# Two-block transformer forward: raw places of its own, in the way down's tiles, for the last step of the first block's projection

## The chip, the cores and the metric

The kernel runs on one core of one Trainium2 chip. The metric is the time of one execution on the device in microseconds (us); less is better. A core has five engines that run side by side and wait for each other by semaphores: TensorE (PE in the rows) multiplies, VectorE (DVE) and ScalarE (ACT) work on elements, GpSimd (POOL) does small work and issues small loads, SyncE (SP) issues most loads. A DMA is issued by an engine's queue and carried out by 16 DMA engines, which write to the on-chip memory.

## The reference

Two transformer blocks of two layers each, 256 tokens, model width 1024, all in fp32. The change touches the first block:

```python
def first_block(x, mem, emb_ln_g, emb_ln_b, w_in, ...):
    h = layer_norm(x, emb_ln_g, emb_ln_b)
    for l in range(DEPTH):                       # DEPTH = 2
        mix = hybrid_mixer(h, w_in[l], ...)      # z = h @ w_in: queries, keys, values and gate logits
        h = layer_norm(ALPHA * h + mix, ln_g[l, 0], ln_b[l, 0])
        xa = memory_cross_attention(h, mem, mem_wq[l], mem_wkv[l], mem_wo[l])
        h = layer_norm(ALPHA * h + xa, ln_g[l, 1], ln_b[l, 1])
        f = swiglu(h, ...) if l % 2 == 0 else moe_swiglu(h, ...)
        h = layer_norm(ALPHA * h + f, ln_g[l, 2], ln_b[l, 2])
    return h
```

The product `h @ w_in` has 1952 columns of queries, keys and values (the projection) and 3072 columns of gates.

## The kernel before, in words

The work is a list of steps, `PHASES`, in one fixed order. A step multiplies 256 tokens, in two tiles of 128, by 1024 rows x 512 columns of one weight matrix. Each layer of the first block begins with four projection steps, `("in", l)`, called P0 to P3 here (P3 has 416 columns), and six gate steps, `("gate", l)`, called G0 to G5. Within P0 and P1 the tiles come first (P0 tile 0, P1 tile 0, P0 tile 1, P1 tile 1), then P2, P3, G0 and so on, both tiles of one step after the other. A tile of a step is 24 products of 128 x 512 (P3: 128 x 416), since every operand is cut into a high and a low part and three of the four products are taken (`three`, lines 618 to 620 of the profile).

A step's weights go through four stations, each in two halves of 512 rows:

- SP loads a half (`load_step`, L435) into its raw place, in two DMAs.
- ScalarE rounds it to the high part `w_hi` (`hi_cut`, L2177).
- VectorE subtracts to get the low part `w_lo` (`lo_cut`, L1300).
- TensorE multiplies. `w_hi` and `w_lo` hold two steps, so the high cut of step s waits until step s - 2 is multiplied.

There is one main raw place, `rawg` (`raw_gu` in the rows), for one step's two halves, and one place aside in the tile `projected`, used by the first step of some phases, `ASIDE`, among them P0. The load of a half waits for the low cut of the half that lay in its place before, `LAY_BEFORE`. All of SP's loads stand in one queue in the order of the steps, so a load that waits holds all that come after it.

VectorE also copies each finished product from its bank into `projected` (`vector_in`, L1991). It runs in program order: when a projection step's last tile has been copied, it makes the low cut of the step two further on, then copies on. TensorE may begin a tile when the tile two before it has been copied.

The way down of the dense feed-forward at the end of layer 0 cuts its weights from `raw_down` into the tiles `down_hi` and `down_lo`, which are each 128 x 2048 fp32. The attention uses the same two tiles for turned heads. The semaphore `s_dn` ("down_multiplied") counts the way down's products. GpSimd issues small loads of its own during the projection: norm gains, the bias tables `in_na_rpb` into `raw_down`, and others; the first products that read them are the bias products behind G0 (L774).

Of the kernel before, what the change touches and what calls it, by code (L numbers as in the profile page):

```python
# [5 lines left out]
F32, F32R, BF16 = mybir.dt.float32, mybir.dt.float32r, mybir.dt.bfloat16  # L6
# [3 lines left out]
P = 128  # L10
# [3 lines left out]
CH = 512  # L14
DEPTH = 2
# [11 lines left out]
NFF = DFF // HCH  # L27
# [29 lines left out]
def numbered(counts):  # L57

    at, n = {}, 0
    for name, c in counts:  # L60
        at[name] = n
        n += c
    return at, n
# [3 lines left out]
PHASES = []  # L67
# [6 lines left out]
STEP, STEPS = numbered(PHASES)  # L74

FFNS = [name for name, c in PHASES if name[0] in ("ffn", "half")]
SLOT, SLOTS = numbered([(name, NFF) for name in FFNS])
# [7 lines left out]
for _name, _c in PHASES:  # L85
    _s = STEP[_name]
# [14 lines left out]


ASIDE = {STEP[_name] for _name, _c in PHASES if _name[0] in ("out", "k", "ffn", "in", "in2", "out2") or _name[0] == "half" and _name != ("half", 0, 0)}
LOADED, LAY_BEFORE, _last = [0] * STEPS, [None] * STEPS, {True: None, False: None}
for _s in range(STEPS):
    LAY_BEFORE[_s] = _last[_s in ASIDE]
    LOADED[_s] = 1 + (0 if LAY_BEFORE[_s] is None else LOADED[LAY_BEFORE[_s]])
    _last[_s in ASIDE] = _s

WIDTH = [CH] * STEPS  # L110
for _l in range(DEPTH):
# [66 lines left out]
def program(nc, A, C, out):  # L178
    ctx = ExitStack()
    with ctx:  # L180
        def sb(name, shape, dt=F32):
            return ctx.enter_context(nc.sbuf_tensor(name, shape, dt))

        def sem(name):
            return ctx.enter_context(nc.semaphore(name))
# [3 lines left out]
        rawd = sb("raw_down", [P, 2, D])  # L189
        wh = sb("w_hi", [P, 2, KT, CH], F32R)  # L190
        wl = sb("w_lo", [P, 2, KT, CH], F32R)
        dh = sb("down_hi", [P, 2, D], F32R)
        dl = sb("down_lo", [P, 2, D], F32R)
        xh = sb("xT_hi", [P, KT, SEQ], F32R)
        xl = sb("xT_lo", [P, KT, SEQ], F32R)
# [63 lines left out]

        def over(name, shape, offset, dt=F32R):  # L260
            return nc.alloc_sbuf_tensor_at(name, shape, dt, offset=offset)
        SEL_R = over("gather", [P, 2, NT, P], at_z + 8 * NT * D, F32)
        SEL_T = over("scatter", [P, 2, SEQ], at_z + 8 * NT * D + 2048)
        YH = over("expert_out_hi", [P, D], at_g)
        YL = over("expert_out_lo", [P, D], at_g + 4 * D)
        Gf = G[:, :, :].rearrange("p t n -> p (t n)")
# [23 lines left out]

        s_ld = [sem("raw_first_half_loaded"), sem("raw_second_half_loaded")]
        s_lda = [sem("raw_aside_first_half_loaded"), sem("raw_aside_second_half_loaded")]
        s_ldd = sem("raw_down_loaded")
        s_hi, s_lo = sem("w_hi_cut"), sem("w_lo_cut")
        s_hid, s_lod = sem("down_hi_cut"), sem("down_lo_cut")
# [3 lines left out]
        s_hth, s_htl, s_dn = sem("hiddenT_hi_cut"), sem("hiddenT_lo_cut"), sem("down_multiplied")  # L299
# [37 lines left out]
        V, T, K, Q, Y = nc.vector, nc.tensor, nc.scalar, nc.gpsimd, nc.sync  # L337
# [61 lines left out]
        def raw_half(s, u):  # L399

            if s in ASIDE:
                return Z[:, u, 0:4 * CH].rearrange("p (k n) -> p k n", n=CH)
            return rawg[:, 4 * u:4 * u + 4, :]

        def loaded(s, u):

            return (s_lda if s in ASIDE else s_ld)[u], 32 * LOADED[s]


        LAST_SUMS = {STEP[a, l]: HEAD[b, l] + n for l in range(DEPTH) for a, b, n in (("out", "mix", 16), ("out2", "mix2", 16))}  # L410
# [11 lines left out]
        def load_step(s, srcs):  # L422
            if s in LAST_SUMS:
                Y.wait_ge(s_av, LAST_SUMS[s])
            if s == STEP["in2", 0]:

                Y.wait_ge(passes[0]["sc"], 2 * EXPERTS)
            for u in range(2):
                if LAY_BEFORE[s] is not None:
                    Y.wait_ge(s_lo, 2 * LAY_BEFORE[s] + u + 1)  # L430
                if s == STEP["half", 0, 0]:

                    Y.wait_ge(passes[0]["lo"], max(p for p in range(len(PIECES)) if p % RAW_RING in (8 + 2 * u, 9 + 2 * u)) + 1)
                for dst, src in srcs[2 * u:2 * u + 2]:
                    Y.dma_start(dst, src).then_inc(loaded(s, u)[0], 16)  # L435

        def load_linear(name, w, c0, amid=None):
            v = w.rearrange("(k p) n -> p k n", p=P)
            n = dict(PHASES)[name]
            for s in range(STEP[name], STEP[name] + n):  # L440
                load_step(s, [(raw_half(s, k // 4)[:, k % 4:k % 4 + 2, 0:WIDTH[s]], v[:, k:k + 2, c0:c0 + WIDTH[s]]) for k in range(0, KT, 2)])
                c0 += WIDTH[s]
                if amid is not None and s == STEP[name]:
                    amid()

        def load_branches(name, wa, wb, wc):
            for m in range(2):
                cs = slice(m * CH, (m + 1) * CH)
                s = STEP[name] + m
                load_step(s,  # L450
                          [(raw_half(s, k0 // 4)[:, k0 % 4:k0 % 4 + 2, :], w[(k0 - r) * P:(k1 - r) * P, cs].rearrange("(k p) n -> p k n", p=P))
                           for w, k0, k1, r in ((wa, 0, 2, 0), (wb, 2, 4, 2), (wb, 4, 6, 2), (wc, 6, 8, 6))])

        def load_ffn(name, wa, wg):
            va, vg = (w.rearrange("(k p) n -> p k n", p=P) for w in (wa, wg))
            for i in range(NFF):
                s = STEP[name] + i
                load_step(s, [(raw_half(s, u)[:, :, m * HCH:(m + 1) * HCH], v[:, 4 * u:4 * u + 4, i * HCH:(i + 1) * HCH])
                                           for u in range(2) for m, v in enumerate((va, vg))])
# [574 lines left out]
        def gather_bank(e, h):  # L1034

            return bank[6] if (e, h) == (0, 1) else bank[7]
# [5 lines left out]
        def tensor_gather(q, e, h):  # L1042
# [5 lines left out]
            for kk in range(4):  # L1048
                ks = slice((4 * h + kk) * P, (4 * h + kk + 1) * P)
                for t in range(NT):  # L1050
                    i = T.matmul(gather_bank(e, h)[:, kk * P:(kk + 1) * P], H[:, t, ks], SEL_R[:, j, t, :], start=t == 0, stop=t == 1)  # L1051
            i.then_inc(q["ga"], 1)

        def tensor_experts(q, begun):
# [3 lines left out]
            def choice(e, _):  # L1058
                j = e % 2
                T.wait_ge(q["xlo"], 2 * e + 2)  # L1060
                for t in range(NT):
                    T.transpose(bank[7][:, t * P:(t + 1) * P], SEL_R[:, j, t, :], ident[:, :])
                for t in range(NT):
                    i = T.matmul(bank[7][:, SEQ:SEQ + 1], SEL_R[:, j, t, :], g8[:, t, e:e + 1], start=t == 0, stop=t == 1)
                i.then_inc(q["tp"], 1)
# [787 lines left out]
        def vector_choose(q, e):  # L1853
            j = e % 2
            at(V, q["tp"], e - 1)
            for t in range(NT):
                i = V.tensor_scalar(SEL_R[:, j, t, :], slot_no, rank[:, t, e:e + 1], chose[:, t, e:e + 1], ALU.is_equal, ALU.mult)
            i.then_inc(q["sel"], 1)
# [311 lines left out]
        def hi_cut(s, halves_=range(2)):  # L2170
            par, width = s % 2, WIDTH[s]
            for u in halves_:
                K.wait_ge(*loaded(s, u))

                if s >= 2:
                    K.wait_ge(s_mm, USED[s - 2])
                K.copy(wh[:, par, 4 * u:4 * u + 4, 0:width], raw_half(s, u)[:, :, 0:width]).then_inc(s_hi, 1)  # L2177
# [513 lines left out]
```

## Time and profile before

| | |
|---|---|
| timed runs | 3001.99, 3026.62, 3026.67 us |
| median | 3026.62 us |
| profiled execution, its own time | 2995.43 us |
| its span, first to last instruction | 2994.1 us |
| TensorE busy | 2878.2 us, 96% of the span |
| VectorE busy | 2055.2 us, 69% |
| ScalarE busy | 1549.6 us, 52% |
| mean granted TensorE clock | 0.991 |

A profile row's times count from the first instruction. Busy TensorE is not TensorE at its peak, since matmuls are pipelined and overlap; the distance of two starts tells the pace.

### The profile page before, as it was taken

The page shows a single profiled execution, that of the slowest core. Times are in us where ns is not written, and L with a number is a line of the kernel's source. Part 1 is how long each engine was busy: PE and PEld are TensorE (multiplying, and loading weights), DVE is VectorE, ACT ScalarE, POOL GpSimd, SP SyncE. Part 2 cuts the span into 40 slices and gives each one's busy share as a digit, 9 for nine tenths or more (in the row PEclk, how much of TensorE's full clock was granted, in tenths as well). Part 3 has the DMA queues.
Part 4 walks back from the last instruction along what each step waited for, and adds up shares of the span by engine and source line. Part 5 has one row for each costly group of instructions (what it writes and reads, how often), then busy time and mean ns, then how long its engine had stood idle before and what let it go on. Part 6 is the DMA issues. An engine that isn't in the chain of part 4 may idle for free.

```text
span 2994.1 us, 36156 instructions
## 1 busy us (share of the span) xinstructions
PE 2878.2 (96%) x13789; PEld 2372.5 (79%) x13789; DVE 2055.2 (69%) x2735; ACT 1549.6 (52%) x1921; POOL 128.9 (4%) x137
## 2 busy tenths in 40 slices
PE   7999999899999999999999989999999999999999
PEld 5788788678777888888888868877778788777787
DVE  5687544567847888988898865577655545777644
ACT  3463344236335777777777643445454444355443
POOL 2100000110000000000000000010000000100000
PEclk9999999999999999999999999999999999999999
DMA  7435366362546999999999855443455556443553
GB/s 225 141 119 178 117 215 203 101 191 93 188 157 252 360 331 350 368 353 332 344 374 354 286 163 197 155 163 126 155 170 194 184 172 208 128 154 128 168 184 127
DMA packets 302403, 629.46 MB, mean 210 GB/s; under 512 B 19768, under 2 KB 136560, under 8 KB 302224
## 3 DMA queue, kind: packets, MB, share of 16 engines
q1 hardware_dynamic: 282384, 555.09, 53.1%
q10 hardware_dynamic: 15104, 58.20, 5.6%
q0 software_dynamic: 4736, 13.77, 2.1%
q8 instruction: 113, 1.85, 0.3%
q14 instruction: 66, 0.54, 0.1%
HBM read 625.94 MB, written 1.05 MB: 209 GB/s over the span
## 4 chain that ended last, share of the span: by engine, by line
PE 83%; DVE 9%; ACT 4%; DMA 2%; issue 1%; POOL 0%; SPq 0%; ACTq 0%; DVEq 0%
PE bank L618 22%; PE bank L620 21%; PE bank L619 21%; PE bank L806 9%; DVE w_lo L1300 4%; ACT w_hi L2177 2%; DMA raw_gu<-in_w_in 2%; PE bank L1051 1%; PE bank L764 1%; PE bank L959 1%; PE bank L968 1%; PE bank L817 1%; PE bank L1071 1%; ACT xT_hi L2206 1%; PE bank L683 0%
## 5 line engine op out<-in xcount | busy, mean ns | idle before, releaser
L618 PE MATMUL bank<-w_hi,xT_hi 128*128 128x512 f32 (+2 forms) x2544 | 1004.3, 395 | 55.4 <-DVE w_lo L1300 17.1
L620 PE MATMUL bank<-w_hi,xT_lo 128*128 128x512 f32 (+2 forms) x2544 | 982.1, 386 | 0.0
L619 PE MATMUL bank<-w_lo,xT_hi 128*128 128x512 f32 (+2 forms) x2544 | 980.9, 386 | 0.0
L1300 DVE TENSOR_TENSOR w_lo<-raw_gu,w_hi 128x2048 fp32r<-128x2048 f32 (+2 forms) x238 | 532.2, 2261 | 193.3 <-ACT w_hi L2177 192.0
L2177 ACT CAST w_hi<-raw_gu 128x2048 fp32r<-128x2048 f32 (+2 forms) x238 | 442.3, 1887 | 337.6 <-DMA raw_gu<-in_w_in 124.3
L618 PEld LDWEIGHTS bank<-w_hi,xT_hi 128*128 128x128 f32 x2544 | 481.4, 189 | 166.2 <-issue 33.8
L620 PEld LDWEIGHTS bank<-w_hi,xT_lo 128*128 128x128 f32 x2544 | 480.8, 189 | 97.5
L619 PEld LDWEIGHTS bank<-w_lo,xT_hi 128*128 128x128 f32 x2544 | 482.0, 189 | 89.6 <-issue 1.0
L1794 DVE TENSOR_TENSOR down_lo<-raw_down,down_hi 128x2048 fp32r<-128x2048 f32 x55 | 126.1, 2293 | 312.4 <-ACT down_hi L2382 312.4
L2382 ACT CAST down_hi<-raw_down 128x2048 fp32r<-128x2048 f32 x55 | 104.9, 1907 | 244.2 <-PE bank L806 242.0
L1850 DVE TENSOR_TENSOR w_lo<-gates,w_hi 128x1024 fp32r<-128x1024 f32 (+1 forms) x150 | 168.6, 1168 | 0.9 <-DVE row_params L1899 0.6
L1850 DVE TENSOR_TENSOR w_lo<-raw_gu,w_hi 128x1024 fp32r<-128x1024 f32 (+1 forms) x146 | 161.7, 1152 | 0.2
L2422 ACT CAST w_hi<-gates 128x1024 fp32r<-128x1024 f32 (+1 forms) x150 | 146.4, 1012 | 13.5 <-PE bank L620 12.9
L2422 ACT CAST w_hi<-raw_gu 128x1024 fp32r<-128x1024 f32 (+1 forms) x146 | 140.1, 1001 | 13.0 <-PE bank L620 12.5
L806 PE MATMUL bank<-down_hi,hiddenT_hi 128*128 128x512 f32 x440 | 136.3, 391 | 4.9 <-DVE hiddenT_lo L1815 4.9
L524 POOL TENSOR_TENSOR rstd<-sums,minus_half 128x1 f32<-128x1 f32 (+5 forms) x32 | 61.2, 1912 | 1793.6 <-DVE sums L1424 1363.9
L806 PE MATMUL bank<-down_lo,hiddenT_hi 128*128 128x512 f32 x440 | 136.2, 391 | 0.0
L806 PE MATMUL bank<-down_hi,hiddenT_lo 128*128 128x512 f32 x440 | 136.2, 391 | 0.0
L618 PE MATMUL bank<-w_hi,stretchT_hi 128*128 128x512 f32 x288 | 113.0, 392 | 0.0
L619 PE MATMUL bank<-w_lo,stretchT_hi 128*128 128x512 f32 x288 | 112.8, 392 | 0.0
L620 PE MATMUL bank<-w_hi,stretchT_lo 128*128 128x512 f32 x288 | 112.6, 391 | 0.0
L2377 ACT ACTIVATE scratch<-bank,rstd 128x256 f32<-128x256 f32 x88 | 41.5, 471 | 114.1 <-PE bank L620 111.4
(349 smaller groups left out, 3946.6 us busy)
## 6 DMA issues: line engine op xcount, KB each, us to landing
raw_gu<-in_w_in SPq DMA_DIRECT2D x152, 512.0 KB, 4.6
raw_down<-in_ffn_w_down ACTq DMA_DIRECT2D x55, 1024.0 KB, 4.9
raw_gu<-in_moe_w_gu SPq DMA_DIRECT2D x90, 512.0 KB, 7.5
gates<-in_moe_w_gu SPq DMA_DIRECT2D x82, 512.0 KB, 7.1
raw_gu<-in_ffn_w_gate SPq DMA_DIRECT2D x82, 512.0 KB, 4.5
raw_gu<-in_ffn_w_up SPq DMA_DIRECT2D x82, 512.0 KB, 5.5
gates<-in_moe_w_down SPq DMA_DIRECT2D x66, 512.0 KB, 6.2
raw_gu<-in_moe_w_down SPq DMA_DIRECT2D x48, 512.0 KB, 6.1
```

Source lines behind the costliest of these rows:

```text
L524: Q.tensor_tensor(rs[:, c0:c0 + width], ss[:, c0:c0 + width], mhalf[:, 0:width], ALU.pow).then_inc(s_root, 1)
L618: T.matmul(acc, ah[:, tok], bh, start=start, stop=False)
L619: T.matmul(acc, ah[:, tok], bl, start=False, stop=False)
L620: return T.matmul(acc, al[:, tok], bh, start=False, stop=stop)
L806: mm = T.matmul(bank[2 * t + m][:, :], x[:, k, tok], w[:, k, m * CH:(m + 1) * CH], start=i == 0 and k == 0 and x is hh and w is dh, stop=i ...
L1300: V.tensor_tensor(wl[:, par, 4 * u:4 * u + 4, 0:width], raw_half(s, u)[:, :, 0:width], wh[:, par, 4 * u:4 * u + 4, 0:width].bitcast(F32), ...
L1794: V.tensor_tensor(dl[:, :, :], rawd[:, :, :], dh[:, :, :].bitcast(F32), ALU.subtract).then_inc(s_lod, 1)
L1850: V.tensor_tensor(CUT_LO[p % CUT_RING][:, cs], RAW[p % RAW_RING][:, cs], CUT_HI[p % CUT_RING][:, cs].bitcast(F32), ALU.subtract).then_inc( ...
L2177: K.copy(wh[:, par, 4 * u:4 * u + 4, 0:width], raw_half(s, u)[:, :, 0:width]).then_inc(s_hi, 1)
L2377: K.activation(SG[:, t, :], bank[4 + t][:, 0:HCH], ACT.Silu, scale=scale).then_inc(s_si, 1)
L2382: K.copy(dh[:, :, :], rawd[:, :, :]).then_inc(s_hid, 1)
L2422: K.copy(CUT_HI[p % CUT_RING][:, cs], RAW[p % RAW_RING][:, cs]).then_inc(q["hi"], 1)
```

## The change

Step P3 of both layers gets a raw place of its own, laid over `down_hi` (first half) and `down_lo` (second half), with semaphores of its own. The main place therefore passes from P2 directly to G0. In layer 1 SP waits, ahead of P3's load, until the feed-forward's last way-down product is done. The cuts read P3 from the new place; what is computed, and the order of work on ScalarE, VectorE and TensorE, is the same.

```diff
-LOADED, LAY_BEFORE, _last = [0] * STEPS, [None] * STEPS, {True: None, False: None}
+
+SPARE = {STEP["in", l] + dict(PHASES)["in", l] - 1 for l in range(DEPTH)}
+LOADED, LAY_BEFORE, _last = [0] * STEPS, [None] * STEPS, {}
 for _s in range(STEPS):
-    LAY_BEFORE[_s] = _last[_s in ASIDE]
+    _place = "aside" if _s in ASIDE else "spare" if _s in SPARE else "main"
+    LAY_BEFORE[_s] = _last.get(_place)
     LOADED[_s] = 1 + (0 if LAY_BEFORE[_s] is None else LOADED[LAY_BEFORE[_s]])
-    _last[_s in ASIDE] = _s
+    _last[_place] = _s
...
+        at_dh = nc.sbuf_base
         dh = sb("down_hi", [P, 2, D], F32R)
+        at_dl = nc.sbuf_base
         dl = sb("down_lo", [P, 2, D], F32R)
...
+        RAW_SPARE = [over(f"raw_spare{u}", [P, 4, CH], (at_dh, at_dl)[u], F32) for u in range(2)]
...
+        s_lds = [sem("raw_spare_first_half_loaded"), sem("raw_spare_second_half_loaded")]
...
+            if s in SPARE:
+                return RAW_SPARE[u][:, :, :]
             return rawg[:, 4 * u:4 * u + 4, :]
...
-            return (s_lda if s in ASIDE else s_ld)[u], 32 * LOADED[s]
+            return (s_lda if s in ASIDE else s_lds if s in SPARE else s_ld)[u], 32 * LOADED[s]
...
+            if s == STEP["in", 1] + dict(PHASES)["in", 1] - 1:
+
+                Y.wait_ge(s_dn, SLOT["ffn", 0] + NFF)
```

SP's queue in layer 0, from the last tokens' load to the first load of G0, before (names: what is written <- what is read; 128x2x416 are P3's loads; `w_lo_cut` is the low cut's semaphore):

```order
L475 DMA token_scratch<-in_x 128x1024
L435 DMA raw_gu<-in_w_in 128x2x512 x4
L435 DMA raw_gu<-in_w_in 128x2x512 [waits w_lo_cut]
L435 DMA raw_gu<-in_w_in 128x2x512
L435 DMA raw_gu<-in_w_in 128x2x512 [waits w_lo_cut]
L435 DMA raw_gu<-in_w_in 128x2x512
L435 DMA raw_gu<-in_w_in 128x2x416 [waits w_lo_cut]
L435 DMA raw_gu<-in_w_in 128x2x416
L435 DMA raw_gu<-in_w_in 128x2x416 [waits w_lo_cut]
L435 DMA raw_gu<-in_w_in 128x2x416
L435 DMA raw_gu<-in_w_in 128x2x512 [waits w_lo_cut]
```

The same piece now (line numbers are 12 higher in the changed file):

```order
L487 DMA token_scratch<-in_x 128x1024
L447 DMA raw_gu<-in_w_in 128x2x512 x4
L447 DMA raw_gu<-in_w_in 128x2x512 [waits w_lo_cut]
L447 DMA raw_gu<-in_w_in 128x2x512
L447 DMA raw_gu<-in_w_in 128x2x512 [waits w_lo_cut]
L447 DMA raw_gu<-in_w_in 128x2x512
L447 DMA raw_spare_49<-in_w_in 128x2x416 x2
L447 DMA raw_spare_50<-in_w_in 128x2x416 x2
L447 DMA raw_gu<-in_w_in 128x2x512 [waits w_lo_cut]
```

P3's four loads have no wait of their own and stand right behind P2's; the wait that follows, ahead of G0's load, is for the low cut of P2, not of P3.

SP's queue in layer 1, from P2's second half to G0's first load, before:

```order
L435 DMA raw_gu<-in_w_in 128x2x512 [waits w_lo_cut]
L435 DMA raw_gu<-in_w_in 128x2x512
L435 DMA raw_gu<-in_w_in 128x2x416 [waits w_lo_cut]
L435 DMA raw_gu<-in_w_in 128x2x416
L435 DMA raw_gu<-in_w_in 128x2x416 [waits w_lo_cut]
L435 DMA raw_gu<-in_w_in 128x2x416
L435 DMA raw_gu<-in_w_in 128x2x512 [waits w_lo_cut]
```

The same piece now:

```order
L447 DMA raw_gu<-in_w_in 128x2x512 [waits w_lo_cut]
L447 DMA raw_gu<-in_w_in 128x2x512
L447 DMA raw_spare_49<-in_w_in 128x2x416 [waits w_lo_cut,down_multiplied]
L447 DMA raw_spare_49<-in_w_in 128x2x416
L447 DMA raw_spare_50<-in_w_in 128x2x416 [waits w_lo_cut]
L447 DMA raw_spare_50<-in_w_in 128x2x416
L447 DMA raw_gu<-in_w_in 128x2x512 [waits w_lo_cut]
```

The order is the same; P3's loads now wait for the low cut of layer 0's P3 and for the feed-forward's last product, and G0's load for the low cut of P2.

## Rows read from the trace of the kernel before

**Rows 1.** Span and mean granted TensorE clock of the core.

```profile
core 0: 2994.1 us, clock 0.991
```

**Rows 2.** TensorE's waits, 0 to 150 us: total us, times, longest.

```profile
PE bank L618 <- DVE projected L1991: 7.8, 2, 5.0
```

**Rows 3.** Chain that ended last, layer 0's projection: start us, us, what.

```profile
40.01 1.92 ACT w_hi L2177
...
41.95 4.51 DVE w_lo L1300 x2
...
46.48 0.37 SPq L435
...
46.89 10.19 DMA raw_gu<-in_w_in
...
57.10 1.59 ACT w_hi L2177
...
58.71 1.89 DVE w_lo L1300
60.60 0.61 DVE projected L1991
```

**Rows 4.** TensorE in order of time, P2's end to G0's start; brackets: idle before.

```profile
55.84 0.39 PE L620 MATMUL bank<-w_hi,xT_lo 128*128 128x512 f32 x1
61.26 0.72 PE L618 MATMUL bank<-w_hi,xT_hi 128*128 128x416 f32 x1 [5.03 <-DVE projected L1991]
...
67.39 0.35 PE L618 MATMUL bank<-w_hi,xT_hi 128*128 128x416 f32 x1
...
73.05 0.39 PE L618 MATMUL bank<-w_hi,xT_hi 128*128 128x512 f32 x1
```

**Rows 5.** Stretches: us, each engine's busy us, granted clock, DMA share, GB/s.

```profile
61.00:67.00 6.00, 5.74 (x17) 5.49 (x18) 3.10 (x3) 2.52 (x2) 0.00 (x0) 0.50 0.73 218
...
573.00:577.00 4.00, 3.82 (x9) 3.07 (x10) 2.24 (x2) 0.00 (x0) 0.00 (x0) 0.50 0.70 228
```

**Rows 6.** VectorE in order of time, layer 0: P1's second low cut, a copy.

```profile
22.22 2.29 DVE L1300 TENSOR_TENSOR w_lo<-raw_gu,w_hi 128x2048 fp32r<-128x2048 f32 x1 [0.37 <-ACT w_hi L2177]
...
46.37 0.69 DVE L1991 COPY projected<-bank 128x512 f32<-128x512 f32 x1
```

**Rows 7.** SP's loads issued at 21 to 26, 44 to 46.4, 46.4 to 60: us to landing.

```profile
raw_gu<-in_w_in SPq DMA_DIRECT2D x4, 512.0 KB, 4.5
...
raw_gu<-in_w_in SPq DMA_DIRECT2D x2, 416.0 KB, 3.6
...
raw_gu<-in_w_in SPq DMA_DIRECT2D x2, 416.0 KB, 8.6
```

**Rows 8.** Chain that ended last, layer 1: the load of P3's second half.

```profile
599.02 7.97 DMA raw_gu<-in_w_in
```

**Rows 9.** TensorE in order of time, layer 1: P1's start, P2's end, P3's and G0's start.

```profile
573.18 0.77 PE L618 MATMUL bank<-w_hi,xT_hi 128*128 128x512 f32 x1 [3.10 <-DVE w_lo L1300]
...
607.98 0.39 PE L620 MATMUL bank<-w_hi,xT_lo 128*128 128x512 f32 x1
611.17 0.46 PE L618 MATMUL bank<-w_hi,xT_hi 128*128 128x416 f32 x1 [2.81 <-DVE projected L1991]
...
620.41 0.50 PE L618 MATMUL bank<-w_hi,xT_hi 128*128 128x512 f32 x1
```

**Rows 10.** Chain that ended last, from layer 0's last products to layer 1's P1.

```profile
557.90 4.58 PE bank L806 x12
...
570.83 2.21 DVE w_lo L1300
```

**Rows 11.** ScalarE in order of time: a high cut of 512 columns (G0).

```profile
60.37 1.90 ACT L2177 CAST w_hi<-raw_gu 128x2048 fp32r<-128x2048 f32 x1 [1.69 <-DMA raw_gu<-in_w_in]
```

**Rows 12.** TensorE in order of time: the first bias product, layer 0.

```profile
83.97 0.59 PE L774 MATMUL bank<-raw_down,scratch 128*128 128x512 f32 x1
```

**Rows 13.** GpSimd in order of time: the last small load issued in this stage.

```profile
49.54 0.56 POOL L519 DMA_DIRECT2D inverse_frequencies<-const_inv_freq  x1
```

## The prediction

> **What bounds the kernel now.** I began with the span and the mean granted clock [rows 1]: 2994.1 us at 0.991. The profiled execution took 2995.43 us, so 1.33 us lie outside the span. Then I read TensorE's waits in the stretch in which the first layer's projection runs [rows 2]: among its waits on VectorE's copies into `projected` the longest is 5.0 us. TensorE is the engine that everything else feeds, so this wait and its fellow in the second layer are what the change can reach.
>
> The chain of waits tells what stands behind the first [rows 3]. ScalarE and VectorE cut P2 (the projection's step 2) from 40.01 to 46.46. Only then does SP issue the second half of P3, into the places that P2 has just left. It lands at 57.08, the high cut takes 1.59, the low cut 1.89, the copy that VectorE has queued behind it 0.61, and TensorE begins P3 at 61.26. The load alone is 10.19 of it. TensorE in order of time shows the other side [rows 4]: the last product of P2 starts at 55.84, TensorE falls idle at 56.23, and the first product of P3 starts at 61.26 after 5.03 us. The granted clock of the stretch after it is 0.50, the lower of the two levels [rows 5].
>
> **The change part by part.** *P3's load moves forward in SP's queue.* In layer 0 it has no wait of its own left. It goes out right behind P2's second half, which waits for the low cut of P1; that ends at 22.22 + 2.29 = 24.5 [rows 6]. Four issues at about 0.4 (one is 0.37 [rows 3]) put the last near 27. P2's own loads took 4.5 to land [rows 7]; with the slowest landing of this stage, 10.19, P3 is in by 37.5.
>
> *P3 is then cut when step P1's products are done,* because the cut buffers are two deep. P2's high cut begins at 40.01, when P0's last product is done. From there to 56.23 TensorE runs three tiles of 24 products, one of P1 and two of P2, so P1 ends after a third, at 45.4. High cuts 45.4 to 48.6 (2 x 1.59); VectorE copies from 46.37 for 0.69 [rows 6], then cuts 47.1 to 50.9 (2 x 1.89). TensorE wants P3 at 56.2: 5 us of cover, and the 5.03 us wait goes.
>
> *What the clock gives back.* P3's 48 products ran from 61.26 to 73.05 = 11.79. The last 30 of them, from 67.39 on, took 5.66 [rows 4]; 48 at that pace are 9.06. So 2.73 was lost to the half clock after the wait, and I count it as gained: layer 0 gains 5.03 + 2.73 = 7.76.
>
> The Trainium skill (TensorE: Matmul & The Clock Gate, section "What's actually happening") says that the number of slow matmuls varies from run to run of one kernel with the phase at which it meets the clock gate. By that rule the 2.73 need not be there in every execution, and the sum would be 8.0 in place of 10.8. The trace agrees in so far as a wait of 3.10 us before 573.18 was followed by a clock of 0.50 [rows 5, 9], and one of 2.81 before 611.17 by products at full pace.
>
> *Layer 1.* The same chain: the load of P3's second half takes from 599.02 to 607.0 [rows 8], P3 begins at 611.17 after 2.81 us of idling, and G0 (the first gate step) begins at 620.41 [rows 9]. The clock did not fall there: 9.24 for 48 products against 9.06. The gain is 2.81 + 0.18 = 2.99. The added wait on the feed-forward's last product holds SP's queue, and all gate loads stand behind it. It costs nothing: those products end at 557.90 + 4.58 = 562.5, and the load ahead of it in the queue waits for the low cut of P1, whose first half ends only at 573.0 (570.83 + 2.21) [rows 10].
>
> *G0's load takes P3's old place,* issued after the low cut of P2 at 44.2 and 46.48. That is where GpSimd's small loads are under way: the two 416 KB pieces of P3 issued there took 8.6, two that were issued ahead of them 3.6 [rows 7]. G0's are 512 KB. Scaled, 10.19 x 512/416 = 12.5, and the second half lands at 59.4. High cut 1.90 [rows 11] to 61.3, low cut 2.29 to 63.6, the copy of P3's first tile, 0.61 as for P2's [rows 3], to 64.2. TensorE asks for G0 at 56.23 + 9.06 = 65.3, so 1.1 us is left. Unscaled, at 57.1, the cuts queue behind the first half's (high to 58.1 and 60.0, low to 60.4 and 62.7), and 2.0 is left. In layer 1 P2 ends at 607.98 + 0.39 = 608.4. The second half, landed at 599.0 + 7.97 x 512/416 = 608.8, queues too: high to 612.2, low to 614.9, copy to 615.5, wanted at 608.4 + 9.1 = 617.4. I take no stall. The bounds are 0 (it lands as P3's did) and, with a landing of twice 10.19, 67.3, cuts and copy to 72.1, a wait of 6.8. I am near the lower end, because the same GpSimd loads of the same size are the company in both.
>
> *Later steps.* G1's halves are issued after G0's low cuts (at the latest 63.6), land 4 to 5 later, and are wanted at 65.3 + 11 = 76 (P2's pace). From G0's end, just before the bias products at 83.97 [rows 12], the chain runs on through ScalarE, VectorE and the next gate loads; each link starts at the end of the one ahead, so it moves forward whole. Two more semaphores and two aliased tiles add no instruction; SP loses two waits in layer 0.
>
> **Sum:** 7.76 + 2.99 = 10.75 us, 0.36%. On the profiled execution's own time that is 2995.43 - 10.75 = 2984.7. The three timed runs are 3001.99, 3026.62 and 3026.67, median 3026.62: 31.2 above the profiled one. Less 10.75 the median gives **3015.9**. A change within 1% (30 us) is about what a measurement of this kernel can't tell from none, and these four times of one kernel show why.
>
> **The rivals.**
>
> *Low level.* The four times lie in two groups, 24.6 us apart within the timed runs. For: the gap is there with nothing changed. If the median of the changed kernel falls into the low group while that of before stays at 3026.62, it reads 2984.7 to 2991.2 (3001.99 - 10.75), 1.2 to 1.4% faster. Against: two of three timed runs are high.
>
> *G0 inherits the stall.* For: it goes out among the same small loads with 23% more bytes, and 1.1 us is little. At the bound above layer 0 waits 6.8, and with the half clock again 2.73 it ends 1.8 behind before, while layer 1 gains 2.99: 3025.4. Against: the load of P3 no longer stands in front of it.
> The Trainium skill (DMA: Bandwidth & Descriptors, section "Issuing engines are not separate DMA queues") holds that transfers issued from different engines share the same 16 DMA engines and interleave, so that G0's bytes are slowed by GpSimd's wherever they meet. By that rule G0's landing is the scaled 59.4, not 57.1; 8.6 beside 3.6 agrees.
>
> *The clock, ending slower.* Place: TensorE's waits that stay, such as that of 3.10 before 573.18, now met 8 to 11 us earlier. Price: 2.73 for a stretch like that from 61 to 67. It decides from four further such stretches on (4 x 2.73 = 10.9); at eight the time is 3026.62 - 10.75 + 21.8 = 3037.7, and for over 1% slower it takes fifteen. For: 0.009 of 2994 us, 27 us, is what the half clock costs now, about the distance between the two groups. Against: the change removes a wait and adds none.
>
> *Given back.* If some link after 84 hangs on a thing that does not move, such as a GpSimd load, TensorE waits there for what it gained: 3026.6. Against: GpSimd's last load of this stage is issued by 50.1 [rows 13], the slowest landing seen is 10.19, and TensorE, which reads the first of them at 83.97, would come 7.8 earlier, at 76.
>
> **How the numbers follow.** Forecast 0.75, low level 0.15, G0's stall 0.04, clock 0.03, given back 0.03. The forecast's own range is three stretches of 2.73 either way, 3007.7 to 3024.1. The low group reaches to 2984.7 less one stretch, 2982. So 2982 to 3024, which leaves out the last two rivals and most of G0's. Faster by over 1% is the low level alone, 0.15; slower by over 1% the far end of the clock rival and a group higher than any seen, 0.02; the rest, 0.83, lies within.
>
> **What would show it.** Right: P3's loads issued near 25 to 27 and 576 to 577; ScalarE's high cut of P3 released by a product of TensorE (near 45.4 and 597.5), not by a DMA; P2's last product followed by P3's first without a gap; the clock near 1.00 through P3; G0 begun at about 65.3 and 617.4. Wrong: a wait ahead of G0 on VectorE's copy or low cut, P2's high cut at 40 waiting for a load that P3's has slowed, or the first bias product waiting for GpSimd's loads.

## The result and the profile after

The changed kernel takes 2984.58 us, the median of 20 executions (2980.05 to 3010.67), beside 2999.02 for 20 executions of the kernel before (2991.04 to 3026.67). The ratio is 0.9932, with a 95% interval of 0.9908 to 0.9955: faster by 0.7%, and certain in sign. The two medians alone lie 14.4 us apart, 0.5%; the ratio on record is not the ratio of the medians, and 5 of the 20 executions of the kernel before lay above 3016, none of the changed kernel's. A second measurement of the same kernel, below, gives 0.9945 [0.9905, 0.9985]. The forecast was 3015.9 us and no change that can be told.

The profiled execution took 2982.16, its span is 2980.8, against 2994.1 [rows 1]. The cores' view of the changed kernel:

```profile
core 0: 2980.8 us, clock 0.992
```

TensorE's waits of the first 150 us, which answer to [rows 2] (what waited, for what; total us, times, longest). The copies into `projected` have lost their wait of 5.0; what is left is one of 2.8, earlier in the stage:

```profile
PE bank L695 <- DVE residual L1449: 10.6, 1, 10.6
PE bank L630 <- DVE xT_lo L1394: 3.2, 1, 3.2
PE bank L630 <- DVE projected L2003: 2.8, 1, 2.8
PE bank L630 <- DVE w_lo L1312: 1.1, 1, 1.1
```

TensorE in order of time, in layer 0 from P2's last product to P3's first, and G0's first (answers to [rows 4]); then the same three places in layer 1 ([rows 9]):

```profile
56.40 0.39 PE L632 MATMUL bank<-w_hi,xT_lo 128*128 128x512 f32 x1
56.62 0.35 PE L630 MATMUL bank<-w_hi,xT_hi 128*128 128x416 f32 x1
...
65.58 0.39 PE L630 MATMUL bank<-w_hi,xT_hi 128*128 128x512 f32 x1
...
596.58 0.39 PE L632 MATMUL bank<-w_hi,xT_lo 128*128 128x512 f32 x1
596.81 0.35 PE L630 MATMUL bank<-w_hi,xT_hi 128*128 128x416 f32 x1
...
605.77 0.39 PE L630 MATMUL bank<-w_hi,xT_hi 128*128 128x512 f32 x1
```

P3 follows P2 after 0.22 us in layer 0 and 0.23 in layer 1: the ordinary distance of two products. G0 begins at 65.58 in place of 73.05, and at 605.77 in place of 620.41.

Why the gap closed is seen on SP and ScalarE. First SP's issues of P3 in both layers, then ScalarE's high cuts of P3 and G0 in layer 0 (brackets: idle before, and what ended it):

```profile
25.41 2.56 SPq L447 DMA_DIRECT2D raw_spare<-in_w_in  x4
...
567.62 2.09 SPq L447 DMA_DIRECT2D raw_spare<-in_w_in  x4
```

```profile
46.00 3.08 ACT L2189 CAST w_hi<-raw_spare 128x1664 fp32r<-128x1664 f32 x2 [1.71 <-PE bank L632]
56.88 3.96 ACT L2189 CAST w_hi<-raw_gu 128x2048 fp32r<-128x2048 f32 x2 [7.80 <-PE bank L632]
```

P3's loads go out at 25.41, some 20 us ahead of those of the kernel before, and both halves are cut in one go at 46.00, released by a product of TensorE and not by a DMA. G0's cut too begins on TensorE's release, but the row above holds both halves (x2), and the second half came only just in time. The last piece of its load, its issue and landing, then the cut of the second half here and in the second profile of the changed kernel, and the copy that VectorE makes ahead of G0:

```profile
47.44 0.47 SPq L447 DMA_DIRECT2D raw_gu<-in_w_in  x1
raw_gu<-in_w_in SPq DMA_DIRECT2D x1, 512.0 KB, 11.5
...
58.92 1.91 ACT L2189 CAST w_hi<-raw_gu 128x2048 fp32r<-128x2048 f32 x1
...
58.81 1.92 ACT L2189 CAST w_hi<-raw_gu 128x2048 fp32r<-128x2048 f32 x1 [0.45 <-DMA raw_gu<-in_w_in]
...
63.23 0.58 DVE L2003 COPY projected<-bank 128x416 f32<-128x416 f32 x1
```

The second half landed at 58.9, and in the second profile ScalarE waited 0.45 for it. VectorE's copy ends at 63.81 and G0 begins at 65.58, so 1.8 us are left. The stretches that answer to [rows 5] (us; busy us of PE, PEld, DVE, ACT, POOL; granted clock; DMA share; GB/s):

```profile
61.00:67.00 6.00, 6.00 (x33) 5.76 (x32) 3.40 (x4) 0.79 (x1) 0.00 (x0) 1.00 0.81 268
...
573.00:577.00 4.00, 3.68 (x9) 2.98 (x10) 0.86 (x2) 0.00 (x0) 4.00 (x7) 0.57 1.17 348
```

The first runs at full clock, 33 products in 6 us where the kernel before had 17. Comparing the starts of TensorE's products one by one over both traces, counted from the first product of each, gives the bill of this pair of executions, in the span of the kernel before: 7.4 us gained by 84; 8.5 by 130 (the waits of 0.65 and 1.42 for VectorE at 120.89 and 123.18 have become one of 1.12 at 114.51), 8.1 of it left at 560; 11.2 by 590, since half clock lasted less long around 573 to 579; 14.4 by 615, of which 3.2 from P2's last product to G0's first in layer 1; 14.6 at the end of the attention; and, after changes of the clock either way, 13.1 at the end.

### The profile page after: what moved, and what is told of

The parts are those of the page before. It is cut to its first block, busy times and chain, and to the rows that moved or that the text cites. A ratio compares the mean times of both kernels' runs of the same rounds, so it can differ in the third digit from the quotient of the medians.

```text
span 2980.8 us, 36157 instructions
## 1 busy us (share of the span) xinstructions
PE 2874.6 (96%) x13789; PEld 2371.4 (80%) x13789; DVE 2055.4 (69%) x2735; ACT 1549.4 (52%) x1921; POOL 128.6 (4%) x137
## 4 chain that ended last, share of the span: by engine, by line
PE 84%; DVE 10%; ACT 3%; DMA 1%; issue 1%; POOL 0%; SPq 0%; ACTq 0%; DVEq 0%
PE bank L630 22%; PE bank L632 21%; PE bank L631 21%; PE bank L818 9%; DVE w_lo L1312 4%; ACT w_hi L2189 2%; PE bank L1063 1%; PE bank L776 1%; PE bank L971 1%; PE bank L980 1%; PE bank L829 1%; DMA raw_gu<-in_w_in 1%; PE bank L1083 1%; PE bank L695 0%; PE bank L906 0%
## 5 line engine op out<-in xcount | busy, mean ns | idle before, releaser
L1312 DVE TENSOR_TENSOR w_lo<-raw_gu,w_hi 128x2048 fp32r<-128x2048 f32 (+1 forms) x234 | 524.5, 2267 | 171.2 <-ACT w_hi L2189 170.1
L2189 ACT CAST w_hi<-raw_gu 128x2048 fp32r<-128x2048 f32 (+1 forms) x234 | 435.9, 1893 | 320.5 <-DVE down_lo L1806 105.7
```

Of the source, the lines that this page charges most:

```text
L1312: V.tensor_tensor(wl[:, par, 4 * u:4 * u + 4, 0:width], raw_half(s, u)[:, :, 0:width], wh[:, par, 4 * u:4 * u + 4, 0:width].bitcast(F32), ...
```

## The experiments

Each run is compared with runs of the kernel before on its own chip. One thing must be known to read the times. In 124 executions the kernel before took 2984.7 to 3010.6 (85 of them, median 2996.8) or 3018 to 3051 (39, median 3024.1), with nothing between. I call these its lower and its upper level.

**One layer at a time.** In the first run only layer 0 has the place of its own (the wait on the feed-forward's last product goes with layer 1's), in the second only layer 1. The edit of the first:

```diff
-SPARE = {STEP["in", l] + dict(PHASES)["in", l] - 1 for l in range(DEPTH)}
+SPARE = {STEP["in", 0] + dict(PHASES)["in", 0] - 1}
```

> The change in the first layer alone. Theory L (the earlier load takes away the wait, layer by layer): the wait ahead of P3 of layer 0 (5.03 us before) is gone and P3 runs at the full clock, 7.8 us up to the start of G0; in layer 1 P3 still waits 2.8 us. The execution gains 7.8 us, ratio 0.9974. Rival K (the measured gain of 14 us at the median is mostly a change in how often TensorE falls to the half clock, not the loads): the gain is not tied to the layers; this kernel gains 14 us as the whole change does, or nothing.

> The change in the second layer alone. Theory L: layer 0 as before (a wait of 5.0 us ahead of P3 and the half clock after it), in layer 1 the wait of 2.8 us is gone; 3.0 us gained, ratio 0.9990, which the times alone will hardly show. Rival K: as for the first-layer kernel, a gain near 14 us or none, whatever the layer.

Layer 0 alone: median 2987.8 of 12, ratio 0.9964 [0.9931, 0.9996]. Layer 1 alone: 2993.59 of 12, ratio 0.9963 [0.9925, 1.0002]. On the lower level alone the medians are 2987.35 and 2992.68, so 9.5 and 4.1 under the 2996.8 of the kernel before, and 13.6 together; the whole change has 2983.7 there (28 of 32 executions, two measurements), 13.1 under. The two parts add up, as far as ten executions of each can tell.

The profile of layer 0 alone keeps the wait of layer 1. It happens to show an execution of 3021.11 us; TensorE in order of time in layer 1 (P2's last product, P3's and G0's first), the stretch behind the wait, and two stretches of its attention:

```profile
599.72 0.39 PE L629 MATMUL bank<-w_hi,xT_lo 128*128 128x512 f32 x1
604.26 0.46 PE L627 MATMUL bank<-w_hi,xT_hi 128*128 128x416 f32 x1 [4.15 <-DVE projected L2000]
...
614.97 0.40 PE L627 MATMUL bank<-w_hi,xT_hi 128*128 128x512 f32 x1
```

```profile
605.00:612.00 7.00, 7.00 (x31) 6.85 (x30) 3.66 (x2) 3.17 (x2) 0.00 (x0) 0.76 0.73 237
```

```profile
695.00:750.00 55.00, 55.00 (x238) 48.56 (x237) 28.92 (x72) 25.17 (x71) 0.00 (x0) 0.50 0.11 39
752.00:757.00 5.00, 5.00 (x47) 5.00 (x47) 4.11 (x15) 3.17 (x11) 0.00 (x0) 1.00 0.01 3
```

Behind P3's wait the clock fell here (0.76 over 7 us), as it had not in layer 1 of the kernel before [rows 9]: from P2's last product to G0's first this execution takes 15.3 us, the kernel before 12.4. From a wait of 0.90 us at 693 on, all of layer 1's attention heads run at half clock, 58.0 us in the record of the clock. Set beside the kernel before, this execution is 5.4 us ahead at 683 and 20.3 behind at 735: 25.7 lost in the heads. That is about the distance of the two levels, 27.3.

The profile of layer 1 alone held a surprise in the layer that it does not touch. Chain that ended last, the load of P3's second half; TensorE at P3; GpSimd's last bias load and the next small load:

```profile
46.66 6.09 DMA raw_gu<-in_w_in
```

```profile
56.94 0.46 PE L630 MATMUL bank<-w_hi,xT_hi 128*128 128x416 f32 x1 [0.93 <-DVE projected L2003]
```

```profile
48.22 0.62 POOL L531 DMA_DIRECT2D raw_down<-in_na_rpb  x1 [4.98 <-issue]
48.82 0.57 POOL L531 DMA_DIRECT2D scratch<-const_window  x1
```

The load was issued as late as in the kernel before, but took 6.09 and not 10.19 [rows 3]; TensorE waited 0.93 and not 5.03, and the clock did not fall. What differs is GpSimd: its run of small loads began at 46.44 in the profile of the kernel before and at 48.82 here, behind the load and not beside it. So the wait that the change removes in layer 0 is not the same in every execution. Seven of the profiles here load P3 late in layer 0: in five the last bias load is issued at 45.1 to 46.4 and the last piece of P3 takes 9.99 to 11.15, in two (this one and the run with the small loads held back, below) at 48.1 to 48.2, and it takes 5.97 to 6.09. What sets GpSimd's moment stays open.

**The places, without the early load.** P3 keeps its own place, but SP waits as before until P2's low cut is done:

```diff
             for u in range(2):
-                if LAY_BEFORE[s] is not None:
+                if s in SPARE:
+                    Y.wait_ge(s_lo, 2 * (s - 1) + u + 1)
+                elif LAY_BEFORE[s] is not None:
```

> P3 has its own raw places, but its load still waits for the low cut of P2, half for half, as before the change; G0's load then follows it at once. Theory L: it is the time of issue that counts, so the wait ahead of P3 comes back at 5 us or more in layer 0 (P3's second half now shares the DMA engines with G0's first) and at 3 us in layer 1; ratio 1.000. Rival P (it is the freed main place, with G0's load no longer behind P3's cut, that gains): the wait ahead of P3 stays, but time is got back at G0 and later; a ratio near 0.997.

2998.56 us, ratio 1.0013 [0.9973, 1.0053]. Both waits are back, in order of time:

```profile
61.88 0.71 PE L632 MATMUL bank<-w_hi,xT_hi 128*128 128x416 f32 x1 [5.99 <-DVE projected L2005]
...
609.02 0.63 PE L632 MATMUL bank<-w_hi,xT_hi 128*128 128x416 f32 x1 [3.55 <-DVE projected L2005]
```

The gain goes with the time of issue. That the place is another one, and that the main place has one guest less, shows no gain by itself, within the 0.4% of this interval.

**The wait filled.** In the kernel before, TensorE makes 22 further products between P2 and P3 of layer 0, whose results nobody reads:

```diff
-            multiply_all(("in", l), first=2)
+            multiply(s + 2)
+            if l == 0:
+                for _ in range(22):
+                    T.matmul(bank[0][:, :], xh[:, 0, 0:P], xh[:, 0:2, :].rearrange("p a n -> p (a n)"), start=True, stop=True)
+            multiply(s + 3)
```

> The kernel before, with 22 further products of 128x512 between P2 and P3 of layer 0, into a bank that nobody reads; they need about 5.0 us, as long as TensorE idles there. Theory L with the clock term: TensorE does not idle, P3 still starts near 61.3, but runs at the full clock, 9.1 us in place of 11.8; G0 starts 2.7 us earlier than before, near 70.3. Rival (the clock falls there for another reason than the idling): P3 still takes 11.8 us.

One execution, 2999.19 us, its span 2997.9. P3's and G0's start, and the stretch behind P3's:

```profile
61.49 0.45 PE L618 MATMUL bank<-w_hi,xT_hi 128*128 128x416 f32 x1 [0.34 <-DVE projected L1995]
...
70.79 0.50 PE L618 MATMUL bank<-w_hi,xT_hi 128*128 128x512 f32 x1
```

```profile
61.00:67.00 6.00, 5.66 (x30) 5.49 (x30) 3.32 (x3) 2.22 (x2) 0.00 (x0) 1.00 0.77 221
```

P3 starts as late as before, but at clock 1.00, and G0 begins 2.3 us earlier than in the kernel before, 2.5 counted from P3's start (9.30 in place of 11.79). In this one execution the half clock went with the idling, and the term of 2.73 was nearly its size.

**Without the company.** In the kernel before, GpSimd holds its window, flip, latent and position loads until P3 is cut:

```diff
+                Q.wait_ge(s_lo, 2 * (STEP["in", l] + 3) + 2)
                 load_small(s_bias, wmask, C["window"])
```

> The kernel before, with one wait more in GpSimd's queue: its window, flip, latent and position loads of each layer wait until P3's low cut of that layer is done, so P3's second half is loaded without that company; P3's load is still issued after P2's low cut. My theory now (the late issue exposes the load, and how much of it shows is set by the GpSimd loads that it meets): the second half lands in 4 to 6.5 us in place of 10.19 (it took 6.09 in the run in which those loads happened to be issued later), TensorE's wait ahead of P3 in layer 0 is 0 to 1.5 in place of 5.03, without the half clock after it (so 5 to 7.7 us gained by G0), and in layer 1 the wait shrinks from 2.81 to under 1.5. The median lies 5 to 10 us under that of before, ratio 0.9967 to 0.9983, if the late small loads themselves are not waited for; if they are, TensorE stops ahead of the bias products (83.97 in before). Rival (late issue alone, no matter what company): waits of about 5 and 2.8 stay and the ratio is 1.000.

2994.98 us, ratio 0.9972 [0.9935, 1.0008], so not told from none. The chain that ended last, then TensorE at P3 and G0 of layer 0 and at P3 of layer 1:

```profile
46.53 5.97 DMA raw_gu<-in_w_in
```

```profile
56.70 0.46 PE L619 MATMUL bank<-w_hi,xT_hi 128*128 128x416 f32 x1 [0.82 <-DVE projected L1992]
67.57 0.50 PE L619 MATMUL bank<-w_hi,xT_hi 128*128 128x512 f32 x1 [1.55 <-DVE projected L1992]
...
601.91 0.46 PE L619 MATMUL bank<-w_hi,xT_hi 128*128 128x416 f32 x1 [1.47 <-DVE projected L1992]
```

The late load lands in 5.97 us, and the wait shrinks to 0.82. But the bias load ahead of the held loads, which the edit does not touch, came at 48.07 in this execution, as late as in the run with layer 1 alone; so this profile doesn't tell what the edit adds to that chance. That some 4 of the 10.19 us went with the company rests on the seven profiles above. In layer 1 the wait of 1.47 lies under the 2.81 to 4.15 of the six other profiles that have it. With the small loads held back, G0's load meets them, and G0 waits 1.55: the stall moves to the load that is in flight beside them and has no time to spare. In the changed kernel P3 is loaded 20 us ahead; G0's load has the company, its last piece takes 11.5, and 1.8 us are left.

**A low cut earlier.** In the changed kernel TensorE still waits 3.12 us at 564.6 for the low cut of layer 1's P1. Here VectorE makes that cut ahead of the second tile's normalization:

```diff
                     add(1)
+                    lo_cut(STEP["in", 1] + 1)
                     vector_norm(("ln2", 0), 1)
...
-                    vector_open(("ln2", 0))
+                    lo_tile(("ln2", 0), 1)
```

> The changed kernel, with the low cut of step P1 of layer 1 moved ahead of the normalization of the second token tile on VectorE. Theory: the wait of TensorE ahead of P1 in layer 1 (3.12 us at 564.6 in the changed kernel, ended by VectorE's low cut) goes, and with it the half clock behind it (573 to 577 at 0.57): 3 to 5.4 us less, ratio to the changed kernel 0.998 to 0.999, span near 2976. Rival: the second tile's normalization is now 4.5 us later (two low cuts of 2.2), TensorE turns that tile next and waits there instead: no gain, or up to 4 us lost.

2983.32 us, the median of 6 (ratio to the kernel before 0.9896 [0.9843, 0.9949]), against 2984.2 for the 32 executions of the changed kernel. In the profile the wait is gone, and the products behind it start 3.1 us earlier. But the span is 2982.5: at 922 us and at 1703 us this execution loses 3.2 to half clock against the first profile of the changed kernel. The changed kernel's own second profile (below) loses 3.4 at the same two places, so the edit need not be the reason. A gain of 3 us is not shown by the medians.

**The two levels.** The forecast went wrong over the level of an execution, so four runs ask where it comes from. In the kernel before I filled the 0.90 us wait among the first heads of layer 1's attention with five products that nobody reads:

```diff
                 if a is not None and a >= 2:
+                    if name == ("mix", 1) and a == 4:
+                        for _ in range(5):
+                            T.matmul(bank[4][:, :], xh[:, 0, 0:P], xh[:, 0:2, :].rearrange("p a n -> p (a n)"), start=True, stop=True)
```

> The kernel before, with five more products (results unused) where TensorE waits 0.90 us among the first heads of layer 1's attention. This is about the level on which an execution lies, not about the change: in one profile of an execution of 3021 us the clock fell there and stayed at half for 58.0 us, worth about 26 us; 17 of 49 timed executions of the kernel before lie above 3010. Theory (the idling there lets the clock fall): with the wait filled, none or one of about 20 executions lies above 3010, the lowest ones stay at 2990 to 3000, and the median is 2994 to 2999. Rival (the fall there has another reason, such as the small products of the heads themselves): the share above 3010 stays near 35%, 5 to 9 of 20.

2994.93 us, ratio 0.9953 [0.9917, 0.9988]; 1 of 12 on the upper level (3020.68), 9 of 29 in the runs of the kernel before beside it. It points to the theory, but 12 executions are few, and where the one on the upper level lost its 26 us no trace shows.

The changed kernel once more, beside them:

> The changed kernel once more, beside the same runs of the kernel before, for two numbers. First the sum: if 10.75 us is the mechanism's worth on each level, the medians of the executions under 3010 differ by 10 to 14 (2984 against 2997). Second the share above 3010: 1 of 20 for the changed kernel, 17 of 49 for the kernel before. If the change has no part in the level, the share here is about a third as well (6 of 20, and the 1 of 20 was luck); if it has one, it stays at 0 to 2 of 20, and the overall medians differ by 14 to 17.

2983.85 us, ratio 0.9945 [0.9905, 0.9985]; 3 of 12 some 23 to 30 above the median of the others (3006.73, 3008.89, 3013.32). With the first measurement that is 4 of 32, median 3009.8, against 39 of 124. On the lower level the change is worth 13.1, on the upper 14.3 (four executions of the changed kernel). Whether it also makes the upper level rarer stays open; a quarter in these 12 is close to the third of the kernel before, and the edit touches nothing in the attention.

Then the opposite. In the changed kernel VectorE makes the low cut of one head five times more, so that TensorE idles 4.5 us and not 0.90; and the same with 20 products in that time:

```diff
+                    for _ in range(5 if name == ("mix", 1) and a == 2 else 0):
+                        settle(V.tensor_tensor(QKL[x], bank[6 + (a + k) % 2][0:d["dk"], :], QKH[x].bitcast(F32), ALU.subtract))
                     V.tensor_tensor(QKL[x], bank[6 + (a + k) % 2][0:d["dk"], :], QKH[x].bitcast(F32), ALU.subtract).then_inc(s_qkl, 1)
```

> The changed kernel, with VectorE doing the low cut of the third head of layer 1's attention five times more (it writes the same numbers), so that TensorE idles there for about 4.5 us in place of 0.90. This is about the upper level of the executions. Theory (idling at this place drops the clock, and among the small products of the heads it does not come back until the projection behind them): nearly every execution is on the upper level, 2984 + 3.6 + 26, so 3010 to 3016, and the profile shows a stretch of some 58 us at half clock. Rival (the place has nothing special, the clock comes back after some microseconds as it does behind the other waits of 2 to 5 us): 2984 + 3.6 + 2 to 3 = 2989 to 2992, and the share on the upper level is as before.

> The same, with 20 products (results unused) on TensorE in the time of that wait, so that everything is as late as in the run before it but TensorE doesn't idle. Theory: no long stretch at half clock, 2984 + 3.6 = 2986 to 2990. If the lateness and not the idling cost the 26 us: the same time as the run before it.

Idle: 3015.17 us, the lowest of 10 executions 3003.79. Idle and filled: 2985.92, 8 of 10 under 2994. TensorE's start behind the wait and three stretches of the first, then two stretches of the second:

```profile
690.92 1.06 PE L725 MATMUL bank<-ident,projected 128*64 128x128 f32 x4 [4.48 <-DVE down_lo L1637]
```

```profile
681.00:686.00 5.00, 5.00 (x30) 3.92 (x29) 2.23 (x5) 2.84 (x5) 0.00 (x0) 1.00 0.00 0
692.00:722.00 30.00, 30.00 (x128) 25.76 (x127) 16.46 (x41) 14.48 (x41) 0.00 (x0) 0.50 0.10 36
...
728.00:735.00 7.00, 7.00 (x57) 6.26 (x57) 6.05 (x16) 4.11 (x13) 0.00 (x0) 1.00 0.41 150
```

```profile
146.00:175.00 29.00, 29.00 (x124) 25.08 (x123) 15.94 (x40) 14.01 (x41) 0.00 (x0) 0.50 0.10 37
687.00:724.00 37.00, 36.87 (x244) 31.11 (x242) 29.33 (x73) 21.76 (x60) 0.00 (x0) 1.00 0.10 30
```

With the idling, the heads of layer 1 run at half clock for 37.5 us; this execution loses 19.3 between 683 and 720, of which 3.6 is the added wait. With the same delay filled, the clock stays at 1.00. The lateness costs next to nothing, the idling 29 us in the median. The second profile shows more: in it layer 0's attention, which has the same 0.90 us wait (0.89 at 144.63 here), fell to half for 30.7 us and lost 13.4.

So the kernel before with the wait filled in both layers (`name[0] == "mix"` in place of `name == ("mix", 1)`):

> The kernel before, with five products (results unused) in the 0.90 us wait of TensorE among the first heads in both layers' attention; the run with layer 1 alone filled had one of 12 executions on the upper level, and another profile showed the long stretch at half clock in layer 0's attention, behind the same wait. 33 of 107 executions of the kernel before lie above 3016. Theory (the upper level comes from these two waits): none of about 12 lies above 3012, median 2994 to 2997. Rival (it comes from elsewhere as well): 3 to 5 of 12 lie above 3016.

2996.3 us, ratio 0.9969 [0.9941, 0.9996], and none of 12 above 3002.94, with 6 of 17 above 3016 in the runs of the kernel before beside it. If the share were the old 39 of 124, none of 12 would come about once in 93 times. So the two waits account for the upper level, as far as 12 executions can show.

**Cut and fill together**, on the changed kernel (layer 1's wait alone filled, with four products, and the earlier low cut):

> The changed kernel with both: the low cut of P1 of layer 1 ahead of the normalization, which took away the wait of 3.1 us in the profile, and four products in the 0.90 us wait of layer 1's attention. If both hold, the executions on the lower level have a median of 2979 to 2982 (2984 in the changed kernel) and at most one of the runs lies 20 us or more above it; ratio to the kernel before 0.990 to 0.993. Rival: what the cut gives is lost again to the clock behind it (as the profile of that run showed, 1.7 above the changed kernel at its end): 2984 again.

2982.9 us, ratio to the kernel before 0.9932 [0.9904, 0.996], the same as the changed kernel's. Against the 32 executions of the changed kernel it is 0.9996, and drawing the runs again and again gives 0.998 to 1.000. Medians may miss something here: of the 18 executions with the earlier cut, in this run and in the one with the cut alone, five took 2974.1 to 2977.9 us, less than the fastest of the 32 (2980.05); the runs are not all of one chip. A better version is not shown, but not ruled out.

## Why the prediction was wrong

**The loads and the cuts: right.** P3's loads went out at 25.41 to 28.0 and 567.62 to 569.7 (forecast near 25 to 27, and 576 to 577 less the 7.8 of layer 0), the high cut of P3 was released by TensorE at 46.00 (45.4), no gap stayed ahead of P3, and the clock was 1.00 through it. G0 began at 65.58 (65.3). The run with the places but a late load shows that the early issue alone does it.

**The terms: right in kind, the second too small for most of the executions profiled.** From P2's last product to G0's first, layer 0 took 17.2 us before and 9.2 now: 8.0 gained where 7.76 was forecast. By 84 us the pair shows 7.4, since the changed kernel came to P2's end 0.7 later. The filled wait agrees with the clock's part (2.5). Layer 1 took 12.4 and now 9.2, so 3.2 gained for a forecast of 2.99. But that the clock did not fall there belonged to the profiled execution. Five other profiles have that wait, 3.20 to 4.15 us long, and need 14.1 to 15.3 us for the same stretch; in four of them the clock fell to half behind it. Beside those the 9.2 of the changed kernel are a gain of 4.9 to 6.1. The Trainium skill (TensorE: Matmul & The Clock Gate, section "What's actually happening"), which the prediction weighed here, holds that the number of slow matmuls varies from run to run of one kernel. The traces agree: behind four waits of 4.83 to 5.99 us in layer 0 the clock fell each time, but P3 took 10.5 to 12.0, against 9.0 at full clock. Not in the sum were 1.2 at 120 us, where TensorE's waits for VectorE became shorter, and a shorter stretch at half clock at 573. The sum of 10.75 stands against 13.3 in the profiled pair and 13.1 between the lower levels. And one idea behind the first term was too simple: I took 5.03 and 2.73 for what every execution loses, but the run with layer 1 alone waited 0.93 there. The late or early issue of GpSimd's small loads went with it.

**G0 does not inherit the stall: right, and with the little room that was forecast.** I let its second half land at 57.1 to 59.4; it landed at 58.9. Of the four pieces the last took 11.5 us. ScalarE waited 0.1 us for that half, 0.45 in the second profile, and 1.8 us were left ahead of G0, where I had 1.1 to 2.0.

**What failed is the last step, "Less 10.75 the median gives 3015.9".** It laid the sum on the median of three timed executions, two of which lay on the upper level, although the profiled execution from which every term was read lay on the lower. In 20 executions of the same kernel the median is 2999.02, and 5 of 20 lie above 3016. On the profiled execution's own time the working gave 2984.7, and the measured median is 2984.58; that they meet within 0.1 is luck, since the pair lies 13.3 apart and not 10.75. The range of 2982 to 3024 holds the measured time only because it was drawn down to take in the low-level rival. With the step fell the sentence that a change within 1% can't be told from none: 20 executions of each kernel give an interval of 0.24% either way, and 0.7% stands out. The spread of four times, which I took for noise, came from two levels, and the change moves both, by 13.1 and by 14.3.

**The rivals.** "Low level" named the time that came (2984.7 to 2991.2), but by a condition that did not: the median of before did not stay at 3026.62. "The clock, ending slower" priced half clock at 27 us, about the distance of the groups; but that is what the profiled execution, on the lower level, loses to it already. The upper level loses about as much again, and where it was traced, that lies in the attention, where the change alters no instruction. "Given back" did not come: 7.4 us by 84 were 8.5 by 130 and 8.1 at 560.

## What to carry to other kernels

Lay the sum on the time of the execution from which its terms were read; when a handful of timed runs fall into groups, look for the group of the profiled one, by its clock, before taking a median. A load that waits for the place of its predecessor's last cut is exposed by the whole chain of landing and two cuts; an earlier issue, which a few idle tiles can buy, takes it off TensorE's path. A row that merges several instructions or loads can hide the one that is late: ask for it alone. A wait of under 1 us ahead of a long run of small products can cost more than one of 5 us ahead of large ones, so see what filling it changes, or give TensorE something else to do there.

## What the runs showed of the hardware

- TensorE's clock can stay at its lower level (0.50, 1.2 GHz) for 30.7, 37.5 and 58.0 us while TensorE is busy all the time, where the work is a chain of small products and transposes (64 to 128 partitions, 64 to 256 columns). It was at full clock again at the end of these heads or late in them. Behind the 5.03 us wait of the kernel before, ahead of products of 416 and 512 columns, the fall was over after 6.8. The Trainium skill (TensorE: Matmul & The Clock Gate, section "What's actually happening") holds that activity releases the throttle. The measurement differs as to this mixture: 55 us with no idle time in the row of 695 to 750 did not release it. The runs do not tell the transposes from the small products.
- The same wait of 0.90 us is mostly harmless and sometimes followed by such a stretch; without the wait, in both layers, no execution of 12 was on the upper level.
- The last 416 KB piece of P3 took 9.99 to 11.15 us in five profiles and 5.97 to 6.09 in two; in those two GpSimd's last bias load was issued 1.7 to 3.1 us later.
- Behind waits of 2.81 to 4.15 us ahead of P3 in layer 1, TensorE's clock fell to half in four profiles and stayed up in two (2.81 and 3.21).
